# Score products of all levels in 64x64 pieces, and level 6 at the end of its own head

### What is the reference?

```python
# S_t = diag(f_t) S_{t-1} + (1 - f_t) i_t^T ; o_t = S_t^T q_t   (per head, S in R^{A_KDIM x A_VDIM})
decay = jnp.exp(jnp.where(causal, diff, -jnp.inf))
scores = jnp.einsum('bhtsk,bhsk->bhts', q_[:, :, :, None, :] * decay, k_)
o = o_inter + jnp.einsum('bhts,bhsv->bhtv', scores, v_)
```

### Which lines change?

Levels 1 to 5 take the form that level 0 had: for each of two groups of keys and each half `t` of 64 keys, one product whose weights are 64 keys and whose moving operand is the 64 queries of those chunks' halves; it writes the 64 output rows of that half. Level 6, whose valid scores are one 64x64 square per chunk, gets a form of its own, also four pieces in alternating halves of the output rows. The old branch of two 128x128 products remains in the source and is not reached. In the order on TensorE, level 6 moves from behind the next head's first gate piece to directly behind level 5 of its own head. The order on VectorE and ScalarE is as before.

```diff
-                elif l == 0:
+                elif l == 6:
+                    for c in range(2):
+                        for t in range(2):
+                            x_ = pe.matmul(bank[t * VD:(t + 1) * VD, c * P + t * VD:c * P + (t + 1) * VD],
+                                           x[:, c * P + t * VD:c * P + (t + 1) * VD],
+                                           x[:, (2 + t) * P + c * VD:(2 + t) * P + (c + 1) * VD], start=True, stop=True)
+                elif l <= 5:
                     for c in range(2):
                         for t in range(2):
                             out = bank[t * VD:(t + 1) * VD, c * P:(c + 1) * P].rearrange("p (b j) -> p b j", b=4)
...
             for h in range(HEADS):
                 gate(h, 0, 0)
-                if h:
-                    level(h - 1, 6)
                 gate(h, 0, 2)
...
                 level(h, 5)
-            level(HEADS - 1, 6)
+                level(h, 6)
```

### What does the profiler show before the change?

One profiled execution on the slowest core, in us unless ns is written; L12 is line 12 of the kernel. 1 busy time (PEld: TensorE's weight loads), 2 busy tenths in 40 slices (PEclk: granted clock), 3 DMA queues, 4 the chain that ended last, 5 costly groups with the idle time before them and its releaser, 6 DMA issues.

```text
span 1970.2 us, 32633 instructions
## 1 busy us (share of the span) xinstructions
PE 1950.4 (99%) x12255; PEld 1700.5 (86%) x12255; DVE 1069.5 (54%) x1814; ACT 879.4 (45%) x1414; POOL 167.5 (9%) x159
## 2 busy tenths in 40 slices
PE   8999999999999999999999999999999999999998
PEld 8989999999988888889888888888889888888887
DVE  6324888556643566577754433444667654424443
ACT  6234888543223544557642322334666533312333
POOL 2004000201100110000001100110014001100100
PEclk9999999999999999999999999999999999999999
DMA  4322111232333323331033332333332133332332
GB/s 142 109 77 86 55 55 54 87 95 87 94 108 107 89 87 115 109 96 44 26 94 96 104 99 85 96 101 86 98 88 66 54 94 93 107 90 86 96 107 75
DMA packets 320582, 174.28 MB, mean 88 GB/s; under 512 B 5216, under 2 KB 317920, under 8 KB 320496
## 3 DMA queue, kind: packets, MB, share of 16 engines
q1 hardware_dynamic: 320496, 173.11, 30.0%
HBM read 170.99 MB, written 2.10 MB: 88 GB/s over the span
## 4 chain that ended last, share of the span: by engine, by line
PE 92%; ACT 3%; issue 2%; DVE 1%; POOL 0%; DMA 0%; SPq 0%; POOLq 0%; ACTq 0%; DVEq 0%
PE ps L2227 54%; PE ps L2233 27%; PE ps L2215 2%; PE ps L2831 2%; PE ps L2380 1%; PE ps L2441 1%; PE ps L2783 1%; ACT scaled_heads L1350 1%; PE ps L2784 1%; PE ps L2805 1%; PE ps L2720 1%; ACT w_hi L822 0%; DVE scaled_heads L2014 0%; POOL bias L794 0%; PE ps L2857 0%
## 5 line engine op out<-in xcount | busy, mean ns | idle before, releaser
L2227 PE MATMUL ps<-z_hi,w_hi 128*128 128x512 f32 (+2 forms) x2032 | 622.7, 345 | 0.0
L1436 DVE TENSOR_TENSOR w_lo<-raw,w_hi 128x1024 fp32r<-128x1024 f32 (+2 forms) x298 | 385.9, 1295 | 432.0 <-ACT w_hi L822 430.7
L2227 PE MATMUL ps<-z_lo,w_hi 128*128 128x512 f32 (+2 forms) x2032 | 614.2, 341 | 0.0
L822 ACT ACTIVATE w_hi<-raw 128x1024 fp32r<-128x1024 f32 (+2 forms) x298 | 328.5, 1102 | 442.3 <-PE ps L2233 407.1
L2233 PE MATMUL ps<-z_hi,w_lo 128*128 128x512 f32 (+2 forms) x2032 | 432.7, 341 | 0.0
L2227 PEld LDWEIGHTS ps<-z_hi,w_hi 128*128 128x128 f32 x2032 | 351.3, 189 | 51.1 <-issue 3.1
L2227 PEld LDWEIGHTS ps<-z_lo,w_hi 128*128 128x128 f32 x2032 | 350.4, 188 | 44.8
L2233 PEld LDWEIGHTS ps<-z_hi,w_lo 128*128 128x128 f32 x2032 | 332.9, 188 | 45.3
L2227 PE MATMUL ps<-g_hi,w_hi 128*128 128x512 f32 (+1 forms) x539 | 209.4, 390 | 0.0
L2227 PE MATMUL ps<-g_lo,w_hi 128*128 128x512 f32 (+1 forms) x539 | 208.7, 389 | 0.0
L758 POOL TENSOR_TENSOR g_lo<-gv,g_hi 128x512 f32 x65 | 84.5, 1300 | 1150.9 <-ACT g_hi L1290 1150.9
(11 more groups left out here) (355 smaller groups left out, 2304.7 us busy)
## 6 DMA issues: line engine op xcount, KB each, us to landing
raw<-w_gate_up SPq DMA_DIRECT2D x88, 512.0 KB, 3.9
raw<-w_down SPq DMA_DIRECT2D x48, 704.0 KB, 4.7
raw<-w_in SPq DMA_DIRECT2D x44, 512.0 KB, 3.8
raw<-w_up SPq DMA_DIRECT2D x44, 512.0 KB, 3.9
raw<-w_out SPq DMA_DIRECT2D x24, 512.0 KB, 4.1
raw<-w_in_b SPq DMA_DIRECT2D x14, 512.0 KB, 3.9
raw<-w_in_a SPq DMA_DIRECT2D x12, 512.0 KB, 4.0
raw<-w_branch SPq DMA_DIRECT2D x8, 512.0 KB, 4.2
```

Source lines behind the costliest of these rows:

```text
L822: act.activation(w_hi[s][:, 0:width], raw[s][:, 0:width], ACT.Copy).then_inc(hi_done, 1)
L1436: dve.tensor_tensor(w_lo[s][:, 0:width], raw[s][:, 0:width], w_hi[s][:, 0:width].bitcast(F32), ALU.subtract).then_inc(lo_done, 1)
L2227: pe.matmul(out, w_hi[s][:, w0 + k * P:w0 + (k + 1) * P], rhs[:, lo:lo + width], start=a, stop=False)
```

### How long did it take before?

| what | us |
|---|---|
| measured runs | 1971.84, 1972.31, 1974.64 (median 1972.31) |
| the profiled execution's own time | 1972.3 |
| its span | 1970.2 |
| PE busy | 1950.4 (99% of the span) |
| DVE busy | 1069.5 (54%) |
| ACT busy | 879.4 (45%) |
| level products L2441, busy, 192 records | 30.5 of the stretch 190 to 346 us |

### Did it help?

New time over old: 1.0018, so close to no change.

The changed kernel takes 1976.65 us (median of 12 runs, 1975.0 to 1978.17) against 1972.26 us (12 runs, 1971.84 to 1974.64). The medians lie 4.4 us apart; the ratio of the runs is 1.0018, 95% interval 1.001 to 1.0025, which makes it slower by about 3.5 us (2 to 5). Its profiled execution took 1975.37 us.

The account below looks back on a forecast made before the run. The prediction took TensorE to bound the heads stage. Its terms, +1 us for entry into pieces, +2.9 for level 6's stall and -1 at the outputs, gave about +3 us: 1975 us, range 1968.5 to 1979.

Parts of the forecast that it names:

- The stage is bound by TensorE: Heads stage: gate products fill TensorE, which hardly waits, so a score level costs what it delays the gate products behind it.
- Levels 1 to 4 in pieces are about even: Levels 1 to 4 on TensorE: pieces quicker, gate products restart later; entry 0 to 2.4 us over levels 1 to 3, taken as 1.
- Level 6 waits for VectorE: Level 6 behind level 5: TensorE stalls 0.41 us for VectorE's multiply in seven heads, +2.9 us.
- Faster pieces only lengthen the wait: Level 6 on TensorE: VectorE's order is unchanged, so quicker pieces would only lengthen the wait; no separate size given.
- About 1 us comes back: Next head's outputs: TensorE waits less there, so about 1 us may come back.
- The slow alternative: Entry into pieces costs as much as the exit, about 0.2 us, in 24 levels: +4.8 + 2.9, 1980 us; slower 0.31.
- the fast one: Exit price of level 0 is its own and the other levels keep 0.2 us each; faster 0.14.

### Why was the prediction right?

The prediction was +3 us (1975 us, 1968.5 to 1979); measured were 1976.65 us and a ratio of 1.0018, about +3.5 us, and in the traces +3.20 us in the heads stage. The main cause of the slowdown is the move of level 6: directly behind level 5 of its own head its products reach TensorE before VectorE has multiplied their queries, and TensorE idles there for 5.3 us in eight heads, where it idled 0.3 us before, in the last head alone. The move alone, with the old products, lengthened the stage by 2.23 us; the full change with VectorE's multiply for level 6 put ahead of another multiply lengthened it by 0.58 instead of 3.20 us. The smaller cause is the form: pieces alone, with level 6 at its old place, lengthened the stage by 1.19 us.

- **The stage is bound by TensorE, so a level costs what it delays the gate products behind it.** Held in part. After the change TensorE, with its wait at level 6, sets the pace of a steady head. In the kernel before, the stretch from the products that build a head's states to the products of its outputs, which holds levels 4 and 5, was bound by ScalarE as well: the outputs started 0.10 us after ScalarE's copy of level 6 (265.47 to 265.57), some 0.08 us later than TensorE could have. That stretch takes 8.14 us in a steady head (heads 0 to 3, counted from 0; 18.95 us on average) before, with pieces alone, with pieces at levels 3 and 4 alone, and with the multiply put first, whatever levels 4 to 6 cost there. The move went past this slack: 8.52 us.
- **Levels 1 to 4 in pieces are about even, with 0 to 0.1 us more on entry from gate products; taken as +1 us.** Right in sum, partly by luck, since the parts cancelled. The entry was 0.10 us, at the top of the estimate, and the third gate product behind the pieces starts 0.34 us after the first, where 0.24 is usual (0.32 behind the old form). A level that stands between gate products (1 and 2) costs 0.12 to 0.13 us more in pieces; level 3, which small products follow, costs 0.07 us less, and level 4, which the states' products of the same form precede, 0.20 us less. That the neighbours do it is read from these places. The price of pieces at levels 4 to 6 didn't reach the stage, since the outputs waited for ScalarE: all of the 1.19 us that pieces alone cost stands ahead of the states, at levels 1 to 3. The Trainium skill, "TensorEngine Tiling (Array Packing)", Key Properties, says that changing the tiling mode drains TensorE. The trace is in line with it: time is lost both on entry into the pieces and behind them.
- **Level 6 waits for VectorE, 0.41 us in each of seven heads, +2.9 us.** The mechanism and nearly the size held. With the move alone a steady head grew by 0.44 us (18.95 to 19.39). The wait was read from the last head of the kernel before, which had this order already: level 6 came 3.61 us after the states' products started there, and 3.61 to 3.62 us with the move alone and with the full change.
- **Faster pieces only lengthen the wait, since VectorE's order is unchanged.** Held: the idle time in a steady head was 0.25 us with the old products and 0.52 us with pieces, and level 6 started no earlier.
- **About 1 us comes back, since TensorE waits less at the next head's outputs.** Held in size, the place in part. Heads 4 to 6 grew by 0.28 to 0.32 us instead of 0.60, some 0.9 us in all. Some 0.6 of it came in heads 4 and 6, ahead of whose outputs TensorE idled 0.8 us each before and not at all after; the rest came in head 5, where the idle time ahead of level 1, a wait for VectorE, fell from 0.48 to 0.34 us.
- **The slow alternative, entry as dear as exit (0.2 us), gives 1980 us; the fast one, that the exit price belongs to level 0 alone.** Neither came: entry was 0.10 us, and the exit price is there at the other levels too (0.72 us from the first piece to the third gate product behind, 0.68 at level 0).

### What carries over to other kernels?

Before moving a product up, look when its last operand is ready, not only whether the engine has room. If one place in the trace already has the new order, its wait is a first estimate for the others; here it held in five of seven heads, and two waited twice as long (1.06 against 0.52 us). Price a new form of product from its first start to the third product behind it, with the neighbours that it will have: these pieces saved busy time at every level (9.2 us in all) and cost time between full products, and they gained only beside small products. A wait made by the order on another engine can be removed there: two VectorE instructions turned around gave back 2.62 us of the change's 3.20, 2.16 of them in the seven heads where the move had brought the wait.

### What did the runs show that was not expected?

The stage has a second bound, so close to TensorE's that the kernel before already stood on it. In the steady heads of that kernel, of pieces alone, of pieces at levels 3 and 4 alone, and of the full change with VectorE's multiply put first, the outputs started 0.10 us after ScalarE's copy of level 6 (265.47 to 265.57 before; 228.65 to 228.75 and 228.15 to 228.25 in the last two), 8.14 us after the states' products. TensorE lost some 0.08 us there per head before, 0.03 with pieces alone, and 0.23 to 0.29 us in the last two; the trace's list counts only the longer of these waits. So of the 0.28 us per head that pieces at levels 3 and 4 freed on TensorE, 0.07 were left. The program has the outputs wait for this copy, and the times agree; that an earlier copy would shorten the stage is not shown, as no run moved it.
